# The query projection as seven half-size products, and a front that starts on half of the tokens

**Trace summary.** How to read it: one execution, slowest core, us unless ns; L and a number is a source line. 1 busy time by engine, 2 the same in 40 slices (tenths; PEclk the granted TensorE clock), 3 DMA queues, 4 the chain that set the end, 5 groups by cost and what they waited for, 6 DMA issues and landing times.

```text
span 756.1 us, 10473 instructions
## 1 busy us (share of the span) xinstructions
PE 745.3 (99%) x4067; PEld 646.6 (86%) x4067; DVE 646.3 (85%) x748; ACT 419.8 (56%) x535; POOL 81.9 (11%) x117
## 2 busy tenths in 40 slices
PE   8999999999999999999999999999999999999996
PEld 7888888888888888888878899889988999899985
DVE  5766688889899686989899999998799879986997
ACT  7424555453644656664548776654465355545555
POOL 3202000121112101001000101010101010000102
PEclk9999999999999999999999999999999999999998
DMA  7727513143237996766965746767677767676703
GB/s 256 248 83 279 168 55 112 57 108 114 72 123 223 293 263 169 222 166 187 301 180 138 222 142 168 211 178 193 190 175 190 200 168 207 183 198 191 196 1 112
DMA packets 69408, 131.22 MB, mean 174 GB/s; under 512 B 2604, under 2 KB 22132, under 8 KB 69364
## 3 DMA queue, kind: packets, MB, share of 16 engines
q1 hardware_dynamic: 50400, 84.18, 33.4%
q0 software_dynamic: 18752, 46.15, 27.6%
q10 hardware_dynamic: 212, 0.28, 0.1%
HBM read 124.29 MB, written 6.32 MB: 173 GB/s over the span
## 4 chain that ended last, share of the span: by engine, by line
PE 90%; DVE 4%; DMA 3%; issue 2%; ACT 1%; SPq 0%; DVEq 0%; ACTq 0%
PE pair L959 38%; PE pair L918 21%; PE pair L727 8%; PE pair L729 8%; PE pair L728 8%; DMA home_raw<-in_w_attn_out 2%; PE pair L774 2%; DVE home_lo L1756 1%; PE pair L749 1%; PE pair L748 1%; PE pair L758 1%; DMA xn<-in_x 1%; PE pair L820 1%; DVE mixed L1948 0%; DVE s_lo_tile L1812 0%
## 5 line engine op out<-in xcount | busy, mean ns | idle before, releaser
L1191 ACT ACTIVATE high<-home_raw 128x2048 fp32r<-128x2048 f32 x91 | 174.3, 1915 | 147.3 <-PE pair L959 96.7
L1756 DVE TENSOR_TENSOR home_lo<-home_raw,high 128x2048 fp32r<-128x2048 f32 x91 | 208.4, 2290 | 37.2 <-ACT high L1191 36.8
L959 PE MATMUL pair<-high,s_hi_tile 128*128 128x512 f32 x440 | 110.3, 391 | 0.0
L959 PE MATMUL pair<-high,s_lo_tile 128*128 128x512 f32 x440 | 110.0, 390 | 0.1
L959 PE MATMUL pair<-home_lo,s_hi_tile 128*128 128x512 f32 x440 | 109.3, 389 | 0.0
L727 PE MATMUL pair<-h,wgt 128*128 128x512 f32 x256 | 101.5, 397 | 0.0
L729 PE MATMUL pair<-h,wgt 128*128 128x512 f32 x256 | 99.9, 390 | 0.0
L728 PE MATMUL pair<-h,wgt 128*128 128x512 f32 x256 | 99.8, 390 | 0.0
L959 PEld LDWEIGHTS pair<-high,s_lo_tile 128*128 128x128 f32 x440 | 82.4, 188 | 17.6 <-DVE s_lo_tile L1812 0.5
L959 PEld LDWEIGHTS pair<-home_lo,s_hi_tile 128*128 128x128 f32 x440 | 82.5, 188 | 17.1
L959 PEld LDWEIGHTS pair<-high,s_hi_tile 128*128 128x128 f32 x440 | 81.8, 188 | 17.2 <-ACT pair L1283 0.5
(11 more groups left out here) (215 smaller groups left out, 1001.8 us busy)
## 6 DMA issues: line engine op xcount, KB each, us to landing
raw<-in_w_in SPq DMA_DIRECT2D x34, 512.0 KB, 4.6
home_raw<-in_w_up SPq DMA_DIRECT2D x16, 1024.0 KB, 5.5
home_raw<-in_w_down SPq DMA_DIRECT2D x16, 1024.0 KB, 5.1
home_raw<-in_w_up POOLq DMA_DIRECT2D x12, 1024.0 KB, 8.3
home_raw<-in_w_down POOLq DMA_DIRECT2D x12, 1024.0 KB, 8.3
home_raw<-in_w_in POOLq DMA_DIRECT2D x7, 1024.0 KB, 8.3
home_raw<-in_w_in SPq DMA_DIRECT2D x7, 1024.0 KB, 6.5
home_raw<-in_w_conv_out SPq DMA_DIRECT2D x4, 1024.0 KB, 5.1
```

The source lines that it names most:

```text
L959: last = mm(pair[region(s, i)][:, b, :], a_[:, k, b * P:(b + 1) * P], w[:, k, :], start=(fresh and kind == 0 and k == 0), stop=(kind == 2 ...
L1191: a(high[n % 2][:, :], home_raw[home_of(s, name)][:, :], ACT.Copy).then_inc(m_hi, 1)
L1756: v.tensor_tensor(home_lo[home][:, :], home_raw[home][:, :], f32(high[n % 2][:, :]), ALU.subtract).then_inc(m_lo, 1)
```

**Timings so far.**

| what | value |
|---|---|
| time, median of 3 runs (757.43 to 758.18) | 757.48 us |
| the profiled execution: time, span | 757.86 us, 756.1 us |
| granted TensorE clock, mean (share of full speed) | 0.997 |
| busy over the span: PE, DVE, ACT | 745.3, 646.3, 419.8 us |
| busy from 20 to 70 us: PE, DVE, ACT (50 us) | 50.0, 32.0, 18.3 us |

**Computes.**

```python
h = rmsnorm(x, attn_norm_g[l])
proj = h @ w_in[l]
u_b, u_c, u_x, q, k, v, g_conv, g_attn = jnp.split(proj, SPLITS, axis=-1)
# q has 1024 columns, k and v 128 each; then short convolution, windowed attention,
# two output projections, gates, w_o, a squared-ReLU MLP and a last rmsnorm
```

**Change tried.** The four q strips become seven products, with sums of weight blocks formed on VectorE (T2) and by accumulating DMAs (T1, T3, T4), and with the results gathered in `qa` by copies and adds. M1 and N2 need the first 256 tokens alone, so they run before the other two blocks of x are transposed, and ahead of the k/v strip, whose h tiles of the second half come in between. The h sums, needed by four of the products now, are formed from the high and low parts and wait in the same places of VectorE's order. The core of the diff:

```diff
+H_SUMS = {M6: 0, M5: 1, M7: 2, M3: 3}
 ... DMA issue (SyncE)
+            load_x(0)
+            load_x(1)
+            load_q_half(M1, 0, 0, q_b11[0])
+            load_q_half(M1, 0, 1, q_b11[1])
+            load_x(2)
+            load_x(3)
+            load_q_half(N2, 1, 0, q_b21[0])
+            load_q_half(N2, 1, 1, q_b21[1])
+            load_q(M7, 0, 1, q_t3_base)
             load_t(S_KV, 0, 0, w_in, COL_KV)
+            sp.wait_ge(xt_ready, 8)
+            load_q(M5, 0, 0, q_t1_base)
+            sp.wait_ge(lo_ready, 2)
+            load_q(M3, 1, 1, q_b22)
 ... DMA issue (GpSimd), accumulating: q_raw[i] += block of w_in
+            pool.wait_ge(q_t3_base, 16)
+            add_q(M7, 1, 1, q_t3_in)
+            pool.wait_ge(q_t1_base, 16)
+            add_q(M5, 0, 1, q_t1_in)
+            store_sum(M6)
+            pool.wait_ge(q_low, 5)
+            add_q(N4, 1, 0, q_t4_in)
 ... TensorE
+            q_product(M1)
+            q_product(N2, {0: late_transposes})
+            kv_strip()
+            pe.wait_ge(q_c11_base, 1)
-            with pe.Fori(0, 2) as i:
-                it = Pass(i, 0, 2)
-                transposed_strip(S_Q, 2, it, 1, 2, h)
-                transposed_strip(S_Q + 1, 2, it, 2, 2, h)
-            value_transposes()
+            q_product(M6)
+            q_product(M5)
+            pe.wait_ge(q_c12_base, 1)
+            q_product(M7)
+            value_transposes()
+            pe.wait_ge(q_c22_base, 1)
+            q_product(M3)
+            pe.wait_ge(q_c22, 1)
+            q_product(N4)
+            pe.wait_ge(q_c11, 1)
 ... q_product(i): 3 kinds x 16 matmuls of 128x256
+                for kind in range(3):
+                    w, a_ = ((whi, ahi), (whi, alo), (wlo, ahi))[kind]
+                        if kind == 0:
+                            pe.wait_ge(q_high, at_ + 3)
+                        elif kind == 2:
+                            pe.wait_ge(q_low, at_ + 3)
+                        if i in HS:
+                            if kind < 2:
+                                pe.wait_ge((hs_split, hs_ready)[kind], H_SUMS[i] + 1)
+                        last = mm(acc[:, f, :], w[:, k, f * P:(f + 1) * P], a_[:, k, :], ...)
 ... ScalarE
+            q_copy(0, 0, M1, q_c11_base)
+            q_high_part(M6)
+            sum_high(M6)
+            sum_high(M5)
+            q_high_part(M5)
+            q_copy(0, 1, M6, q_c12_base, -1.0)
+            sum_high(M7)
+            q_high_part(M7)
+            q_copy(1, 1, M5, q_c22_base)
+            sum_high(M3)
+            q_high_part(M3)
+            q_high_part(N4)
+            hi_chunks(S_MIX)
+            q_copy(1, 0, N4, q_c21)
 ... VectorE
+            scale_x(0)
+            scale_x(1)
+            for k in range(4):
+                tile_high(k)
+            for k in range(4):
+                tile_low(0, k, k)
+            q_low_half(M1, 0)
+            q_low_half(M1, 1)
+            scale_x(2)
+            for k in range(4, 8):
+                tile_low(0, k, k)
+            scale_x(3)
+            q_low_half(N2, 0)
+            q_low_half(N2, 1)
+            late_low(0)
+            lo_chunks(S_KV, chunks=(0,))
+            late_low(1)
+            lo_chunks(S_KV, chunks=(1,))
+            late_low(2)
+            late_low(3)
+            q_sum_t2()
             h_s3()
             h_s2()
+            q_low_part(M6)
+            sum_low(M6)
             h_s1()
+            (the four klo operations)
+            sum_low(M5)
+            q_low_part(M5)
+            sum_low(M7)
             h_s4()
+            q_low_part(M7)
+            sum_low(M3)
+            q_add(0, 0, N2, q_c11_base, q_c11, ALU.add)
+            q_low_part(M3)
+            q_add(1, 1, M7, q_c22_base, q_c22, ALU.subtract)
             (the vnat copy)
+            q_low_part(N4)
+            q_add(0, 1, M3, q_c12_base, q_c12, ALU.add)
+            lo_chunks(S_MIX)
```

More of the change, by code:

```diff
@@ L32 @@
 SC = 256
-S_KV, S_Q = 0, 1
-S_MIX = S_Q + 4
+S_KV = 0
+S_MIX = 1
 S_OUT = S_MIX + 3 * 4
@@ L40 @@
 MOVING = ("B11", "B21", "T2", "T1", "T3", "B22", "T4")
+H_SUMS = {M6: 0, M5: 1, M7: 2, M3: 3}
+LATE_TILES = (0, 4, 1, 5, 2, 6, 3, 7)
+KV_ORDER = (0, 1, 4, 5, 2, 6, 3, 7)
 def t5_bucket(dist):
@@ L296, in build @@
         hs_lo = [place(f"hs_lo{i}", [P, 4, 2 * P], F32R, offset=o + BUF // 2) for i, o in enumerate(hs_at)]
-        hs_sum = [place(f"hs_sum{i}", [P, 4, 2 * P], offset=o + BUF // 2) for i, o in enumerate(hs_at)]
+        hs_sum = [place(f"hs_sum{i}", [P, 4, 2 * P], offset=two[2] + BUF // 2 if i == 1 else o + BUF // 2)
+                  for i, o in enumerate(hs_at)]
         hs_part = place("hs_part", [P, 4, 2 * P], offset=hs_at[0])
+        pr_at = two_at + 4 * KV * T
+        q_at = {M1: ring[4], N2: ring[5], M6: pr_at, M5: one_at + BUF, M7: one[2], M3: ring[1], N4: pr_at}
+        ql_at = {**q_at, M1: ring[0], N2: one_at, M6: ring[0]}
+        q_raw = {i: place(f"q_raw{i}", [P, 2048], offset=o) for i, o in q_at.items() if i != N4}
+        q_raw[N4] = q_raw[M6]
+        q_lo = {i: place(f"q_lo{i}", [P, 2048], F32R, offset=o) for i, o in ql_at.items()}
+        q_hi = [place(f"q_hi{i}", [P, 2048], F32R, offset=ring[6 + i]) for i in range(2)]
         g_hi, g_lo = (place(n, [P, 4, 2 * P], F32R, offset=one[3] + o) for n, o in (("g_hi", 0), ("g_lo", BUF // 2)))
@@ L332, in region @@
             return {N2: 2 if s == WO else n2, M5: other, M3: other}.get(i, chain)
-        B_SC, B_PT, B_PV, B_VT = 2, 4, 6, 7
+        B_SC, B_PT, B_PV, B_VT = 2, 4, 6, 3
+        B_KV, B_TILE = 2, 2
+        Q_REGION = {N2: 0, M5: 2, M3: 2}
         def sem(name):
@@ L352, in build @@
         h_hi, h_ready = sem("h_hi"), sem("h_ready")
-        first_hi, first_lo = sem("first_hi"), sem("first_lo")
+        q_b11, q_b21 = ([sem(f"{n}{e}") for e in range(2)] for n in ("q_b11_", "q_b21_"))
+        q_b22 = sem("q_b22")
+        q_t1_base, q_t1_in, q_t3_base, q_t3_in, q_t4_in, q_t2 = (
+            sem(n) for n in ("q_t1_base", "q_t1_in", "q_t3_base", "q_t3_in", "q_t4_in", "q_t2"))
+        q_high, q_low, q_prod = sem("q_high"), sem("q_low"), sem("q_prod")
+        q_c11, q_c12, q_c22, q_c21 = (sem(n) for n in ("q_c11", "q_c12", "q_c22", "q_c21"))
+        q_c11_base, q_c12_base, q_c22_base = (sem(n) for n in ("q_c11_base", "q_c12_base", "q_c22_base"))
         k_hi, vt_done, v_ready, conv1 = sem("k_hi"), sem("vt_done"), sem("v_ready"), sem("conv1")
@@ L426, in build @@
         HS = (M7, M6, M5, M3)
+        Q_ORDER = (M1, N2, M6, M5, M7, M3, N4)
         def corner(i, j):
@@ L515, in load_t, with q_weights, load_x, load_q_half @@
                     load_chunk(2 * s + a, 2 * step, it, v[:, 4 * a:4 * a + 4, cols(col, SC)])
-            for b in range(TB):
+            def q_weights(kh, nh, k0, n):
+                return w_in.rearrange("(k p) n -> p k n", p=P)[:, cols(4 * kh + k0, n), cols(COL_Q + 512 * nh, 512)]
+            def load_x(b):
                 sp.dma_start(xn[:, b, :], x[b * P:(b + 1) * P, :]).then_inc(x_in[b], 16)
+            def load_q_half(i, kh, e, done):
+                sp.dma_start(q_raw[i][:, 1024 * e:1024 * e + 1024].rearrange("p (k n) -> p k n", k=2),
+                             q_weights(kh, 0, 2 * e, 2)).then_inc(done, 16)
+            def load_q(i, kh, nh, done):
+                sp.dma_start(q_raw[i][:, :].rearrange("p (k n) -> p k n", k=4), q_weights(kh, nh, 0, 4)).then_inc(done, 16)
+            load_x(0)
[7 more added lines that the diff above has]
+            load_q(M7, 0, 1, q_t3_base)
             load_t(S_KV, 0, 0, w_in, COL_KV)
-            load_t(S_Q, 0, 0, w_in, COL_Q)
-            for i in range(1, 3):
-                load_t(S_Q + i, 0, 0, w_in, COL_Q + SC * i)
+            sp.wait_ge(xt_ready, 8)
+            load_q(M5, 0, 0, q_t1_base)
+            sp.wait_ge(lo_ready, 2)
+            load_q(M3, 1, 1, q_b22)
             sp.wait_ge(ext_step, 1 + BUCKETS)
@@ L526, in _ @@
             sp.wait_ge(bias_out, 16)
-            sp.wait_ge(xt_ready, KT)
+            sp.wait_ge(q_prod, 6)
+            load_t(S_MIX, 3, 0, w_in, COL_C)
+            sp.wait_ge(q_prod, 8)
             band = bass.AP(bias_rows, 0, [[1, P], [3 * P, HEADS], [1, 2 * P]])
             sp.dma_start(bias[:, :, :], band).then_inc(bias_in, 16)
[L530 to L535, removed]
+            sp.wait_ge(q_prod, 12)
+            for n in range(4):
+                if n:
+                    load_t(S_MIX, 3, n, w_in, n * SC + COL_C)
+                load_t(S_MIX + 1, 3, n, w_in, n * SC + COL_X)
+                load_t(S_MIX + 2, 3, n, w_in, n * SC + COL_B)
             def load_block(s, kh, nh):
@@ L638, in _, with store_sum @@
                 g.memset(t, 0.0).then_inc(zeroed, 1)
-            for k in range(4):
-                pool.wait_ge(hs_ready, k + 1)
+            pool.wait_ge(q_t1_base, 16)
+            add_q(M5, 0, 1, q_t1_in)
+            def store_sum(i):
+                pool.wait_ge(hs_ready, H_SUMS[i] + 1)
+                k = HS.index(i)
```

(220 more changed lines are left out.)

60 lines of the change are left out of this document (26 added, 34 removed).

**Outcome.** Change in run time: +0.37%.

The kernel takes 760.47 us (median of 7 runs, 758.78 to 761.72) against 757.59 us for the kernel before beside it (7 runs, 757.43 to 758.18): a ratio of 1.0037, with a 95% interval of 1.0028 to 1.0047. That is 2.9 us more, where 1.2 us less was forecast, and it lies 0.7 us above the stated range.

What follows compares the result with a forecast made beforehand. TensorE was taken to bound the kernel, with VectorE becoming the limit: without stalls the strip starts near 62 us, 5 us of stalls put it near 67.3, 1.2 earlier than before. Forecast 756.3 us, range 753.5 to 759.8.

Steps and rivals of the forecast that it cites:

- The seven products cost 0.118 us a matmul, 4 us less in all: TensorE's q products before the first mixer strip: 336 half-width matmuls take 39.7 us where 192 took 43.7.
- M1, the first, can start near 9 us: Start of the q products on TensorE: near 9 us instead of 13.6, about 4.5 us earlier, 2.1 going back to transposes.
- without a stall the strip would start at 62: First mixer strip on TensorE: would start at about 62 us if no wait came before it, against about 68.5 before.
- VectorE turns into the limit: Stretch from 9 us to the first mixer strip: VectorE's tiles, low parts, T2 and h sums hold TensorE up.
- the late h tiles end near 27: VectorE's work laid out in order behind its waits: the late h tiles end near 27 us.
- TensorE waits 1.5 us in the middle of N2: TensorE within the second product: waits some 1.5 us for the last x block's norm.
- M6's low activations come near 39: TensorE in front of M6: low activations come from VectorE near 39 us, while TensorE is free at 37.
- the low parts of M5 and M7 come 1 to 2 us late each: TensorE at M5 and M7: VectorE's low parts arrive about 1 to 2 us late for each.
- 5 us of stalls in all: TensorE before the first mixer strip: all its waits together counted as 5 us.
- strip near 67.3: First mixer strip on TensorE, stalls included: starts near 67.3 us, 1.2 us earlier than before.
- The strongest way to the other side: T3 lands after 27 us, shifting everything behind T2 on VectorE; 3 us give 759.5 us; chance of slower 0.25.
- Behind the strip nothing moves: Everything after the first mixer strip starts: expected unchanged, so only the strip's start counts.

**Why the change made the kernel slower, and where the prediction failed.**

The main cause is one transfer that lands late at the head of an in-order queue. The weight sum T2, which M6 (the first product with a sum of h) multiplies, needs T3, and T3 is made by a plain 1 MB load followed by an accumulating one. The load landed at 18.36 us, the accumulating transfer at 29.68. VectorE was ready for T2 at 25.96 and waited 3.74 us, while the h sums behind T2 needed nothing from it. With the accumulating transfer left out, T2 started 3.67 us earlier, the first mixer strip 3.68 us earlier, and the kernel took 756.88 us and not 760.47. With the h sums merely put ahead of T2 and every transfer kept, it took 758.00 us. Even without the late landing the change is hardly a gain: 756.88 us is 0.9992 of the time before, with an interval that reaches 1.0001.

The size carries through because two engines stand in line behind T2: VectorE forms the sums, and ScalarE then makes the high parts that TensorE reads. From the start of T2 to the start of M5 (the second product with sums) it is 17.1 us with T3's addition left out (26.03 to 43.16) and 17.1 with TensorE's wait in front of M6 filled by 40 transposes (29.72 to 46.86, and 30.21 to 47.35 in a second trace). From M5 to the strip it is 23.5 to 23.6 us in all of them, TensorE without a gap. So with this order of the work the strip starts 40.7 us after T2 does, whenever that is.

Point by point:

- *The seven products cost 0.118 us a matmul, 4 us less in all; M1, the first, can start near 9 us; without a stall the strip would start at 62.* Right in direction, and 1.5 us too hopeful: a group of 16 took 1.92 us, 0.120 apiece, so 7 x 48 of them are 40.3 us against 43.7, a gain of 3.4; M1 started at 9.57 us, the k/v strip ended at 34.25. Without any wait behind it the strip would start at 34.25 + 5 x 5.76 + 0.44 = 63.5 us (five products, and the value transposes).
- *VectorE turns into the limit; the late h tiles end near 27; TensorE waits 1.5 us in the middle of N2, the second product, for the last x block.* VectorE was the limit only through its sums and with ScalarE behind it, as the next point shows. The late h tiles ended at 25.96. The 1.5 us of waiting did not happen: the sixteen transposes started at 17.58 us and N2 went on at 19.25, hardly more than their own time.
- *M6's low activations come near 39, and the low parts of M5 and M7 come 1 to 2 us late each; 5 us of stalls in all; strip near 67.3.* This is the step that failed. It laid VectorE's work out end to end and let T2 start as soon as VectorE was free, at 27 us at the latest, so the landing of T3 stood in the sum at nothing. T2 started at 29.70, TensorE stood for 5.15 us in front of M6, and the strip started at 70.40. With the transfer out of the way the strip started at 66.72, near the predicted 67.3, but in part by luck: two errors cancelled. The start without stalls was 1.5 us too early in the sum, and of its 5 us of stalls 2.5 came, 1.27 us at M6 and 1.19 at M5. They were not waits for low parts either, but for high ones, M6's high activations and M5's high weights. These wait for the same sums and then for ScalarE, and the prediction had no term for them. M6's low activations were ready at 37.83 us, when TensorE needed them at 37.88.
- *The strongest way to the other side: T3 lands after 27 us, and 3 us of that give 759.5.* This is what happened: T3 landed at 29.68, VectorE idled for 3.74 us, and the kernel took 760.47. (Its sum is 0.2 us off: 3 us on top of 756.3 are 759.3.) The mechanism was named rightly and then given too little weight, 0.25 for any slower outcome. An estimate shows what was missing. The block loaded first landed at 18.36 us; with the median of 8.3 us that transfers of this kind from this queue took before, T3 would have landed at 26.7, 0.7 us after VectorE was ready. It took 11.3, so most of the wait is the length of this one transfer.
- *Behind the strip nothing moves.* Nearly: of the 4.2 us between forecast and measurement 3.1 lie in front of the strip, and 0.7 us of the profiled span were lost behind it. A block of `w_attn_out` is loaded plainly and then accumulated onto. From the load's issue to the accumulating transfer's issue it took 9.2 us (346.06 to 355.30) where it took 7.9 before (344.24 to 352.17), so ScalarE's high part came late and TensorE stood for 0.38 us:

```profile
366.27 1.92 ACT L1351 ACTIVATE high<-home_raw 128x2048 fp32r<-128x2048 f32 x1 [5.97 <-DMA home_raw<-in_w_attn_out]
```

The line is of the changed kernel's ScalarE. The same stretch sorts all the traces into two groups. Before, and in the three traces of kernels with transposes added between the k/v strip and M6, the load took 7.9 to 8.1 us; in the four traces without added transposes (the changed kernel twice, the h sums ahead of T2, T3's addition left out) it took 9.2 to 9.4. From the strip to the last transposes of `mixed` it was 327.6 to 327.7 us with the transposes added and 328.8 to 329.2 in the changed kernels without (328.16 before). So this stretch, and not TensorE's clock in front of M6, holds what adding them gained: side by side the filled kernel took 1.24 us less, with a strip that started later. Nor is the clock behind the longer load: with T3's addition left out it stayed at 1.00 around M6, and the load took 9.3 us. Why the load is faster with them was not settled. It lies some 300 us behind the added transposes, and nothing was tried that isolates it.

The half clock that TensorE got after the wait looked like a second cause, and the traces give it no part. The granted clock of the changed kernel in windows of 2 us (PE busy (x), PEclk, DMA share, GB/s):

```profile
34.00:36.00 2.00, 0.25 (x2) 1.00 1.13 209
36.00:38.00 2.00, 0.00 (x0) 0.61 1.03 188
38.00:40.00 2.00, 0.60 (x3) 0.50 0.00 0
40.00:42.00 2.00, 2.00 (x11) 0.50 0.04 8
42.00:44.00 2.00, 2.00 (x14) 0.69 0.55 221
44.00:46.00 2.00, 2.00 (x19) 1.00 0.93 305
```

TensorE fell idle at 34.25 us. The granted clock fell to 0.50, which is 1.2 GHz, between 36 and 38 us and came back between 42 and 44, and M6's first 16 matmuls took 3.55 us and not 1.92 (39.40 to 42.95). "TensorE: Matmul & The Clock Gate" of the Trainium skill, in its Part 1, says that an idle array is given half of the clock's pulses, 1.2 GHz; the 0.50 here agrees. But with 40 transposes in the gap and the clock at 1.00 from 34 to 46 us, the strip started at 70.41 us, as without them, because M5's high weights were not there before 46.8 anyway. In the changed kernel ScalarE makes them here:

```profile
44.89 1.90 ACT L1230 ACTIVATE q_hi<-q_raw 128x2048 fp32r<-128x2048 f32 x1
```

From the start of M6 to the start of M5 it was 7.52 us at the low clock (39.40 to 46.92) and 7.44 with the gap filled (39.42 to 46.86), where TensorE waited 1.20 us for these weights instead.

**What to carry to other kernels.**

When a change puts an operation that waits for a transfer at the head of an in-order engine, give the landing its own term in the sum: its issue can be no earlier than its predecessor's landing, and its duration is better bounded from transfers that ran beside others than from the median (here 11.3 us where the median had been 8.3). Work that doesn't need the transfer goes ahead of it; here a change of order alone brought back 2.5 us. And before pricing a slow clock or a gap on the busiest engine, ask what the next product waits for: if it is another engine's chain, filling the gap buys nothing there, as the strip's 70.41 against 70.40 us shows.

**What the runs showed of the hardware.**

- The 1 MB accumulating transfer of T3 took 11.3 us (18.38 to 29.68), and 11.2 to 11.4 in three more traces with the same order of work, where transfers of this kind had a median of 8.3 us before. In the same time two plain loads of 1 MB were in flight, and the DMA engines' mean busy share from 20 to 34 us was 0.98 (0.71 before). "DMA: Bandwidth & Descriptors" of the Trainium skill, in its rules for kernel authors, says that transfers issued from different engines interleave on the same 16 DMA engines; the busy share fits that and does not show the interleaving itself. No run moved the two loads away, so that they are what lengthened the transfer is an inference.
- A gap of 2.1 us on TensorE (34.56 to 36.67 us, with the h sums put ahead of T2) was followed by a granted clock of 0.52 from 38 to 40 us. After one of 1.3 us (with T3's addition left out) the clock stayed at 1.00 from 34 to 46 us.
- The kernels in which T2 waits for T3 spread more widely. With the gap filled, the times went from 757.33 to 761.13 us on one occasion and from 757.30 to 759.69 on another, and the changed kernel's from 758.78 to 761.72 and from 760.43 to 762.41. The three kernels in which VectorE did not wait for T3 stayed within 0.5 to 0.9 us. In the two traces with the gap filled T2 started at 29.72 and at 30.21 us, after a transfer that began at 18.48 and at 18.79. That a time which hangs on one landing varies with it fits these numbers; no run isolates it.
